# Block sums of a down projection added onto slots that are kept, with one difference made by VectorE

## The edit

The blocks are multiplied in another order, with `m3` third. `n2`, `n6`, `m3` and `n4` are loaded into four slots a, b, c, d. VectorE writes `m1` = `m3` - `n4` into slot a during the up phase (at its seventh tile), in place of ScalarE's negation and one added block. `m5` and `m7` are no longer loaded: when `m3` and `n4` have been split, a second block is added onto what lies in their slots. A group moves eight blocks in place of eleven. In the up phase VectorE makes the remainder of the tile before ahead of the tile's own relu. The plain down units of the fourth group use all four slots in place of two, and the reload of `bias` into the memory of two of them waits for their splits.

```diff
-FAST_BLOCKS = ("n2", "n6", "n4", "m1", "m3", "m5", "m7")
+FAST_BLOCKS = ("n2", "n6", "m3", "n4", "m1", "m5", "m7")
...
                 if block and roles is None:
                     at = (at + at % 2) % (2 * N_RAW)
-                    roles = [N_RAW, N_RAW + 1, at // 2, 1 - at // 2]
-                if block or (name[0] == "up" and name[2]):
-                    slot = roles[0]
-                    roles = roles[1:] + roles[:1]
+                    roles = N_RAW, N_RAW + 1, at // 2, 1 - at // 2
+                last_downs = name[0] == "down" and not block
+                if block or last_downs or (name[0] == "up" and name[2]):
+                    a, b, c, d = roles
+                    slot = ({"n2": a, "n6": b, "m3": c, "n4": d, "m1": a, "m5": c, "m7": d}[block] if block else
+                            roles[name[3]])
                     halves = [2 * slot, 2 * slot + 1]
                     before[u] = [last[2 * slot]] if last[2 * slot] is not None else []
-                    at = 2 * slot if slot < N_RAW else at
+                    if block == "m7":
+                        roles, at = (b, a, c, d), 2 * c
...
-        first_block = {"n2": (1, 0), "n6": (0, 0), "n4": (1, 1), "m3": (0, 0), "m5": (0, 0), "m7": (0, 1)}
-        added_block = {"n2": (1, 1), "n6": (1, 0), "m1": (0, 0), "m5": (0, 1), "m7": (1, 1)}
+        first_block = {"n2": (1, 0), "n6": (0, 0), "m3": (0, 0), "n4": (1, 1)}
+        added_block = {"n2": (1, 1), "n6": (1, 0), "m5": (0, 1), "m7": (0, 1)}
...
-        def scalar_negated(act, u):
-
-            act.wait_ge(*landed(u - 1))
+        def vector_difference(dve, u):
+
+            dve.wait_ge(*landed(u - 2))
+            dve.wait_ge(*landed(u - 1))
             for before in raw_before[u]:
-                act.wait_ge(*split.when("unit", before))
-            act.e.activation(raw_flat(u), raw_flat(u - 1), ACT.Copy, scale=-1.0).then_inc(*negated.mark(("unit", u)))
+                dve.wait_ge(*split.when("unit", before))
+            dve.e.tensor_tensor(raw_flat(u), raw_flat(u - 2), raw_flat(u - 1), ALU.subtract).then_inc(*difference.mark(("unit", u)))
 
         def pool_added(pool, u):
 
             block = fast_block(u)
-            pool.wait_ge(*(negated.when("unit", u) if block == "m1" else landed(u)))
+            if block in first_block:
+                pool.wait_ge(*landed(u))
+            else:
+                pool.wait_ge(*difference.when("unit", unit_at[plan[u][0][:3] + ("m1",)]))
+                pool.wait_ge(*split.when("unit", u - 3))
             pool.e.dma_start(raw_view(u), down_block(u, *added_block[block]), accum_op=ALU.add
...
-                    if c == NC - 2 and s < FAST_STEPS:
-                        scalar_negated(act, unit_at["down", layer, s, "m1"])
...
-                    relu(s, c)
                     if c:
                         remainder(s, c - 1)
+                    relu(s, c)
                     if c % 2 and (s < FAST_STEPS or c < NC - 1):
                         split_upto(dve, u + 2)
                     if s < FAST_STEPS:
                         combine(s, c)
+                        if c == NC - 2:
+                            vector_difference(dve, unit_at["down", layer, s, "m1"])
...
-            for n in (0, 3):
-                pool.wait_ge(*split.when("unit", unit_at["up", 0, FAST_STEPS, n]))
+            for n in range(2):
+                pool.wait_ge(*split.when("unit", unit_at["down", 0, FAST_STEPS, n]))
             pool.e.dma_start(bias[:, :, :], sheared_bias).then_inc(*bias_in.mark(("again",), by=16))
```

More of the change, by code:

```diff
@@ L459, in build_program @@
         tile_full, rounded, split = signal("tile_full"), signal("weight_rounded"), signal("weight_split")
-        negated, added_in = signal("weight_negated"), {block: signal(f"added_in_{block}") for block in ("n2", "n6", "m1", "m5", "m7")}
+        difference, added_in = signal("weight_difference"), {block: signal(f"added_in_{block}") for block in ("n2", "n6", "m5", "m7")}
         (setup, dsa, att0, mlp0, kv, nsa, mlp1, mix, fox, dn, rec, merge, ffn, ple) = (
@@ L553, in load_unit @@
             block = fast_block(u)
-            if block == "m1":
+            if block and block not in first_block:
                 return
-            earlier = [v for v in range(u % (2 * N_RAW), u, 2 * N_RAW) if fast_block(v) != "m1"]
+            earlier = [v for v in range(u % (2 * N_RAW), u, 2 * N_RAW) if not fast_block(v) or fast_block(v) in first_block]
             for v in raw_before[u] + earlier[-1:]:
@@ L582, in unit_ready @@
             block = fast_block(u)
+            if block == "m1":
+                return difference.when("unit", u)
             return added_in[block].when("unit", u) if block in added_block else landed(u)
-        def scalar_negated(act, u):
-            act.wait_ge(*landed(u - 1))
+        def vector_difference(dve, u):
+            dve.wait_ge(*landed(u - 2))
+            dve.wait_ge(*landed(u - 1))
             for before in raw_before[u]:
-                act.wait_ge(*split.when("unit", before))
-            act.e.activation(raw_flat(u), raw_flat(u - 1), ACT.Copy, scale=-1.0).then_inc(*negated.mark(("unit", u)))
+                dve.wait_ge(*split.when("unit", before))
+            dve.e.tensor_tensor(raw_flat(u), raw_flat(u - 2), raw_flat(u - 1), ALU.subtract).then_inc(*difference.mark(("unit", u)))
         def pool_added(pool, u):
             block = fast_block(u)
-            pool.wait_ge(*(negated.when("unit", u) if block == "m1" else landed(u)))
+            if block in first_block:
[3 more added lines that the diff above has]
+                pool.wait_ge(*split.when("unit", u - 3))
             pool.e.dma_start(raw_view(u), down_block(u, *added_block[block]), accum_op=ALU.add
```

## The program it belongs to

```python
def sq_relu_mlp(h, w_up, w_down):
    return jnp.square(jax.nn.relu(h @ w_up)) @ w_down
```

## The kernel as it stood

| what | value |
|---|---|
| time, median of 3 runs | 2282.23 us (2280.24 to 2286.14) |
| the profiled execution's own time | 2282.37 us |
| its span | 2280.2 us |
| TensorE matmul busy | 2224.9 us, 98% |
| VectorE busy | 1251.0 us, 55% |
| ScalarE busy | 952.6 us, 42% |
| GpSimd busy | 354.6 us, 16% |
| moved by DMA | 242.55 MB; GpSimd's queue 39.09 MB of it |
| mean granted TensorE clock | 0.993 of full speed |

### One profiled run, no edit

One profiled execution on the slowest core, in us unless ns is written; L12 is line 12 of the kernel. 1 busy time (PEld: TensorE's weight loads), 2 busy tenths in 40 slices (PEclk: granted clock), 3 DMA queues, 4 the chain that ended last, 5 costly groups with the idle time before them and its releaser, 6 DMA issues.

```text
span 2280.2 us, 28188 instructions
## 1 busy us (share of the span) xinstructions
PE 2224.9 (98%) x11733; PEld 1853.4 (81%) x11733; DVE 1251.0 (55%) x1891; ACT 952.6 (42%) x1372; POOL 354.6 (16%) x319
## 2 busy tenths in 40 slices
PE   7799999999999999999999999999999999999998
PEld 6468889888876678898988878888888888888887
DVE  3874655674236646565656675554333446465553
ACT  5664433433225635344344574542322343233343
POOL 0561100002200011000021303332101211000020
PEclk9899999999999999999999999999999999999999
DMA  4204768643460026966636345334345333333331
GB/s 159 83 1 149 176 173 221 162 120 105 134 190 25 1 88 151 238 170 146 187 61 93 47 37 64 49 47 74 65 102 93 98 87 96 108 93 103 92 111 56
DMA packets 233083, 242.55 MB, mean 106 GB/s; under 512 B 8392, under 2 KB 192148, under 8 KB 232829
## 3 DMA queue, kind: packets, MB, share of 16 engines
q1 hardware_dynamic: 214621, 201.67, 34.0%
q0 software_dynamic: 18304, 39.09, 8.9%
q10 hardware_dynamic: 32, 0.01, 0.0%
HBM read 238.62 MB, written 4.74 MB: 107 GB/s over the span
## 4 chain that ended last, share of the span: by engine, by line
PE 80%; DVE 8%; DMA 6%; ACT 4%; issue 1%; POOL 1%; SPq 0%; DVEq 0%; ACTq 0%; POOLq 0%
PE bank L630 21%; PE bank L632 21%; PE bank L631 20%; PE bank L2654 5%; PE bank L2840 2%; DVE weight_lo L616 2%; DMA weight_raw<-in_w_down 2%; DMA bias<-in_w_down 2%; DMA mlp_room<-in_w_down 2%; ACT weight_hi L607 2%; PE bank L953 2%; PE bank L1981 1%; PE bank L804 1%; PE bank L814 1%; DVE dsa_latents L1307 1%
## 5 line engine op out<-in xcount | busy, mean ns | idle before, releaser
L630 PE MATMUL bank<-h_hi,weight_hi 128*128 128x512 f32 (+1 forms) x1568 | 615.8, 393 | 4.7 <-DVE h_lo L736 3.6
L632 PE MATMUL bank<-h_hi,weight_lo 128*128 128x512 f32 (+1 forms) x1568 | 612.2, 390 | 0.0
L631 PE MATMUL bank<-h_lo,weight_hi 128*128 128x512 f32 (+1 forms) x1568 | 611.8, 390 | 0.0
L616 DVE TENSOR_TENSOR weight_lo<-weight_raw,weight_hi 128x2048 fp32r<-128x2048 f32 (+5 forms) x163 | 341.6, 2097 | 289.1 <-ACT weight_hi L607 288.9
L607 ACT ACTIVATE weight_hi<-weight_raw 128x2048 fp32r<-128x2048 f32 (+5 forms) x166 | 287.7, 1735 | 229.3 <-PE bank L632 190.0
L630 PEld LDWEIGHTS bank<-h_hi,weight_hi 128*128 128x128 f32 (+1 forms) x1568 | 294.5, 188 | 68.5 <-issue 7.3
L632 PEld LDWEIGHTS bank<-h_hi,weight_lo 128*128 128x128 f32 (+1 forms) x1568 | 294.4, 188 | 63.2
L631 PEld LDWEIGHTS bank<-h_lo,weight_hi 128*128 128x128 f32 (+1 forms) x1568 | 294.7, 188 | 61.3
L630 PE MATMUL bank<-hidden_hi,weight_hi 128*128 128x256 f32 (+1 forms) x800 | 241.0, 301 | 11.6 <-DVE weight_lo L616 9.3
L632 PE MATMUL bank<-hidden_hi,weight_lo 128*128 128x256 f32 (+1 forms) x800 | 239.2, 299 | 0.0
L631 PE MATMUL bank<-hidden_lo,weight_hi 128*128 128x256 f32 (+1 forms) x800 | 238.7, 298 | 0.0
(11 more groups left out here) (446 smaller groups left out, 3455.3 us busy)
## 6 DMA issues: line engine op xcount, KB each, us to landing
weight_raw<-in_w_down SPq DMA_DIRECT2D x32, 1024.0 KB, 5.7
weight_raw<-in_w_up SPq DMA_DIRECT2D x44, 512.0 KB, 4.8
weight_raw<-in_w_up SPq DMA_DIRECT2D x20, 1024.0 KB, 7.4
weight_raw<-in_w_in SPq DMA_DIRECT2D x20, 1024.0 KB, 9.6
weight_raw<-in_w_down POOLq DMA_DIRECT2D x14, 1024.0 KB, 10.3
weight_raw<-in_w_in SPq DMA_DIRECT2D x24, 512.0 KB, 8.7
bias<-in_w_down SPq DMA_DIRECT2D x10, 1024.0 KB, 8.5
mlp_room<-in_w_down SPq DMA_DIRECT2D x10, 1024.0 KB, 7.4
```

The costliest lines, as they stand in the source:

```text
L616: dve.e.tensor_tensor(split_flat(v, 1), raw_flat(v), f32(split_flat(v, 0)), ALU.subtract).then_inc(*split.mark(("unit", v)))
L630: pe.e.matmul(o, w[0], x[0], start=start, stop=False, skip_group_check=onto)
L631: pe.e.matmul(o, w[0], x[1], start=False, stop=False, skip_group_check=onto)
L632: return pe.e.matmul(o, w[1], x[0], start=False, stop=stop, skip_group_check=onto)
```

## Measured

Run time went up by 0.57%.

The changed kernel takes 2296.78 us (median of 6 runs, 2294.67 to 2300.18) against 2283.18 us for the kernel before in the same runs: ratio 1.0057, 95% interval 1.0044 to 1.0070, so 13 us slower. The profiled execution has a span of 2293.5 us; 223.68 MB were moved in place of 242.55 MB.

What follows compares the result with a forecast made beforehand. TensorE, busy for 98% of the span, was taken to set the end, with about 12 us of waits to win back. The sum was 2282 - 8 = 2274 us, range 2269 to 2281.

Steps and rivals of the forecast that it cites:

- The order of relu and remainder: Up phase: the earlier remainder was taken to give something, size not stated, which VectorE's difference may eat.
- VectorE's idle time in the up phase: Up phase: the difference costs VectorE some 2.3 us where it has idle time; no term in the sum.
- The transfers: m7, about 1.7 us late in layer 0's third group, comes sooner; 8 us of weight waits saved over six groups.
- The way to slower that was named: m7's addition, queued behind m5's, lands some 6 us late in six groups: 26 us more, 2308 us; slower 0.04.

## Looking back

### Why the prediction was wrong

The changed kernel is 13 us slower (ratio 1.0057) because VectorE now makes the remainder of the tile before ahead of each up tile's relu. With the relu put back first and nothing else touched, the changed kernel took 2277.5 us, 0.9982 of the time before; with that order alone put into the kernel before, it took 2303.6 us, 1.0096 of it, though some 12 us of that came by another way: ScalarE's negation for m1, which the change does away with, came later too, and m7's weight with it.

**The order of relu and remainder: taken for a small gain, cost 17 us.** The change makes the remainder ahead of the relu, and the prediction said of VectorE's difference that it "may eat what the earlier remainder gives": it took the new order for a gain, without a price, and did not ask what VectorE and ScalarE wait for in it. The remainder needs what ScalarE rounds, and ScalarE's next square needs the relu. With the relu first, VectorE does it while ScalarE rounds, and the loop over two tiles takes 9.36 us in the first group of a layer. With the remainder first, VectorE waits 1.40 us for ScalarE and ScalarE then waits for VectorE: 10.94 us. TensorE's pace for two up tiles is 10.88 us in the later groups (relus at 411.36 and 422.24). At 9.36 us the two engines gain on TensorE, at 10.94 us they never do. This costs most where they start behind: in the first group the relu can't begin until the norm's factor is there (232.01 us into the kernel before). Before, VectorE had caught up by the last tile, and TensorE waited 0.50 us for it; in the changed kernel TensorE stands for 7.5 us in that group of each layer. From the runs with the full difference the order costs 1.0057 - 0.9982 = 0.75%, from those with a difference of 64 columns 1.0026 - 0.9953 = 0.73%: 17 us either way, some 4 us more or less by the intervals of the ratios. Of these some 3.4 us are half clock behind the longer waits, as an estimate: in the changed kernel's first groups 36 matmuls more than with the relu first follow the one ahead by 0.21 us in place of 0.12, and with the difference of 64 columns it is 35 more.

**VectorE's idle time in the up phase: true of the old order and the later groups, not of the first groups or of the new order.** The prediction put no price on the 2.28 us difference in its sum, since VectorE idled there. In the kernel before, in the third group of layer 0, VectorE idles 2.08 us ahead of the last relu:

```profile
433.12 0.69 DVE L1741 SCALAR_TENSOR_TENSOR mlp_room<-bank,norm_scratch 128x512 f32<-128x512 f32 x1 [2.08 <-PE bank L632]
```

In the first group it has no idle time to spare at that place. And the new order uses up the idle time of the later groups: in the changed kernel TensorE waits 1.5 to 1.7 us for the remainders in each of those four, and with the difference cut to 64 of its 2048 columns (the others not written) 0.4 us in all four together. Cutting it so was worth 0.31% with the remainder first (1.0057 to 1.0026) and 0.29% with the relu first (0.9982 to 0.9953): 7 us, again some 4 us more or less. One group was taken for six, and the idle time of one order for that of the other.

**The transfers: right in sum, not in the group that was read.** The prediction expected 8 us from m7's weight coming sooner: it read the weight as 1.7 us late in the third group of layer 0, and gave all six groups most of that. With the order put back and the difference cut, what is left of the change runs at 0.9953, 10.7 us faster. In the profiles 6.5 us of it are weight waits (10.3 to 3.8 us) and 3.6 us are matmul busy time (2224.9 to 2221.3 us): a wait of 2.97 us had been followed by a stretch at a granted clock of 0.50, half of full speed, which went with the wait. The Trainium skill, "TensorE: Matmul & The Clock Gate", section "What's actually happening", has two such levels, 1.2 GHz after idling and 2.4 GHz when busy; the granted clock of 0.50 and 1.00 agrees. But in the third group of layer 0 TensorE had waited only 0.6 us for m7, though ScalarE got it 1.7 us late, and 0.2 us are left: the pair of additions starts 1.2 us sooner after the group's first relu and takes 19.2 us in place of 18.3, so m7 comes only 0.4 us sooner. The first groups gave 4.2 us of the 6.5: there m7 comes some 3 us sooner (57.6 us after the first relu in place of 60.5 in layer 0). And 1.0 of the 10.3 us lies outside the two layers. That the expected 8 us came near the sum is in part luck.

**The way to slower that was named did not happen.** It had m7's addition queue behind m5's and land 6 us late. In the third group of layer 0 of the changed kernel the pair took 19.4 us, ScalarE got m7 1.6 us late, as before, and TensorE's longest wait for split weights was 1.3 us. The slowdown came from VectorE and ScalarE.

The parts add up: 17 us for the order, 7 us for the difference, 10.7 us back, 13 us in all. No run separates the half clock from the wait itself, so its share stays an estimate; after the 7.5 us wait of layer 0 the clock stays at 0.50 until about 271 us, and matmuls go at 10 to 12 in 2 us in place of 19 or 20.

### What to carry to other kernels

When two engines hand a tile back and forth, the place of one instruction decides whether they overlap or take turns: write down what each waits for in both orders, and compare the loop's period with the pace of the engine that they feed. Read the first pass of a repeated stage by itself, since it often begins late and has no idle time where the later ones do. A saved transfer is worth what TensorE stood still for it and the slow clock behind that wait, and a few instructions slipped into the same change can cost more than it brings.

### What the runs showed of the hardware

Two waits of the same length left TensorE's clock in different states. In the changed kernel with the relu put back first, TensorE waits 2.4 us for the hidden remainders in the first group of either layer. Behind that of layer 0, which ends at 260.77, the granted clock is 0.56 and 0.59 in the two stretches from 262 to 266 us and is back at 1.00 in the one after. Stretches of that kernel in layer 0, in the columns used above:

```profile
262.00:264.00 2.00, 2.00 (x12) 2.00 (x12) 2.00 (x4) 0.00 (x0) 0.00 (x0) 0.56 0.00 0
264.00:266.00 2.00, 2.00 (x13) 2.00 (x12) 0.19 (x1) 0.00 (x0) 0.00 (x0) 0.59 0.00 0
266.00:268.00 2.00, 2.00 (x19) 2.00 (x19) 0.00 (x0) 0.75 (x1) 0.00 (x0) 1.00 0.04 8
```

In layer 1 the wait ends at 901.75, and the clock stays up:

```profile
902.00:904.00 2.00, 2.00 (x19) 2.00 (x19) 2.00 (x2) 0.00 (x0) 0.00 (x0) 1.00 0.03 8
```

A shorter wait can cost clock where a longer one doesn't: in the kernel before, TensorE waits 1.87 us for m7 in layer 1, until 938.88, and the granted clock is 0.66 over the stretch from 938 to 942 us:

```profile
938.00:942.00 4.00, 3.12 (x16) 3.15 (x17) 3.03 (x2) 1.02 (x1) 0.00 (x0) 0.66 0.60 173
```

So the price of a wait can differ by a microsecond or more from one pass to the next of the same code.
